# Two-layer hybrid backbone on 8 cores: RMSNorms moved into the phases without their closing barrier, gate weights loaded through the weight slots, two attention copies given to ScalarE

## The chip, the cores and the metric

The kernel runs on all 8 cores of one Trainium2 chip. Every core runs the same program on its own tokens: two context sequences of 256 tokens and one latent sequence of 1024, 1536 tokens in all. The metric is the device time in microseconds (us) of the slowest core, from its first to its last instruction and what lies around that. Nothing is exchanged between the cores.

## What is computed

Two layers, each a modulated RMSNorm, one wide input projection split over three token mixers, a gated merge, and a SwiGLU feed-forward part (FFN) behind a second modulated RMSNorm. Cut to what the change touches:

```
h = _rmsnorm(x, norm1_g) * (1 + scale1) + shift1
z = h @ w_in
qa, ka, va, qm, km, vm, om, gm, fu, bg = jnp.split(z, ...)
qa = _rmsnorm(qa.reshape(B, T, N_Q_HEADS, HEAD_DIM), q_norm_g)
ka = _rmsnorm(ka.reshape(B, T, N_KV_HEADS, HEAD_DIM), k_norm_g)
# latent tokens: qa = _rope_2d(qa), keys = [cached keys, _rope_2d(ka)]
attn = _attend(qa, keys, vals)
...
gm = gm + gate_b                         # the 16 gate columns of the mLSTM
hm, st_f, st_b = _mlstm_bidir(qm, km, vm, gm, st_fw, st_bw)
...
x = x + gate1 * (merged @ w_out)
h2 = _rmsnorm(x, norm2_g) * (1 + scale2) + shift2
fg, fv = jnp.split(h2 @ w_ffn_in, 2, axis=-1)
x = x + gate2 * ((silu(fg) * fv) @ w_ffn_out)
```

## The kernel before

The residual stream `xT` (float32) and its normalised copy `hT` (bf16) stay on chip as 128 channels by 8 blocks by 1536 tokens. A layer is a row of phases: `norm(l, 1)`, `attention_phase`, `mlstm_phase`, `fourier_phase`, `merge_phase`, and `ffn_phase`, which begins with `norm(l, 2)`.

There is no scheduler. Each engine runs its instructions in the order in which the Python code writes them, one queue for each of PE, ACT, DVE, POOL and SP. A small helper keeps for every named tile who wrote and who read it last, and puts the needed semaphore waits ahead of an instruction. `P.barrier()` makes PE, ACT, DVE and SP wait until all that was issued so far is done; POOL, which issues the weight loads, takes no part, and neither do the weight slots' own semaphores.

**Weight slots.** Weights go through four slots `wb0` to `wb3`, handed out in rotation by `wslot()`. A load into a slot waits for the last matmul that read it, and loads are issued in program order from POOL's queue. In layer 0 the attention phase also streams 20 slabs of the modulation weights `w_ada` through the four slots; the last three of them are used at the phase's very end.

**`norm`.** 24 squares on ACT (L1362), each followed by a matmul with a matrix of ones (L1364), then for each of the three 512-token blocks: a square root on ACT (L1374), a reciprocal on DVE (L1377), and 8 pairs of a multiply on DVE (L1381, into `ntmp`) and a scale-and-shift on ACT (L1383, into `hT`). A barrier ends it.

**Attention, first part.** After loads of the cached keys (`kc`) and values (`vcs`) on SP's queue, the cached keys are doubled (`kdup`, DVE L1126), transposed on PE (L1117) and copied to `kT2` (DVE L1120). Then 12 token tiles of 128 go through a pipeline of two stages, written in the order stageA(0), stageA(1), stageB(0), stageA(2), stageB(1) and so on. stageA(t) has 16 projection matmuls of 512 columns (L1138, L1142), then on ACT the value copy (L1146) and two squares (L1159, L1161), on DVE the sum over each head (L1165), the square root on ACT (L1168), and on DVE reciprocal, four multiplies and, for the 8 latent tiles (4 to 11), six rotary operations (L1207 to L1217). For the 4 context tiles an ACT cast (L1195) stands in place of the rotary operations. It ends with the doubling of the keys into `kdup` (DVE L1221). stageB(t) transposes queries (PE L1231) and keys (PE L1117) and copies them to `qT` (ACT L1234) and `kT2` (DVE L1120, in `ktranspose`). A barrier, and then the softmax part follows.

**mLSTM, first part.** 96 matmuls on the slab `w_in[1024:1536]` (L674), each group copied by ACT (L678) for a convolution on DVE (from L681), then a barrier. After it SP loads the 16 gate columns (`wg_raw`), DVE clears and fills two small weight tiles `wgi` and `wgf` (L711 to L714), and PE runs 48 gate matmuls (L722). The initial states `C0s` are loaded by SP at the phase's start and cast by DVE (L659).

**FFN.** For each of 22 hidden blocks and each of the three token blocks, 8 + 8 matmuls (L598, L602) into two PSUM banks, a SiLU on ACT (L609) and a multiply on DVE (L611). Token block 0 comes first, then 1, then 2. PSUM has 8 banks, handed out in rotation by `bank()`.

## Time and profile before

| what | value |
|---|---|
| median of the runs | 2974.76 us |
| the runs | 2972.14 and 2977.39 us |
| the profiled execution, its own time | 2976.82 us |
| its span on the slowest core (core 2) | 2975.3 us |
| PE matmul busy | 2111.2 us, 71% of the span |
| DVE, ACT busy | 1071.2 us (36%), 984.7 us (33%) |
| the four norms, first square to barrier | some 50 to 55 us each |

The profile is one execution on the slowest core; its own time is 1.5 us more than its span and 2.1 us above the median. In its rows a time is counted from the span's start. A busy engine in the table is one that executes; what an edit is worth has to be read from the stretch in which it lies, from which engine the others wait for there.

### The profile page before, as it was taken

Reading aid. Unit: us, or ns where it says so; the run is one execution under the profiler, and the core shown is the slowest. Engines: PE = TensorE matmul, PEld = TensorE weight load, DVE = VectorE, ACT = ScalarE, POOL = GpSimd, SP = SyncE. Lnnn points to the kernel's source line nnn. Section 1 sums busy time; section 2 is a strip of 40 time slices with the busy share of each in tenths; the row PEclk is TensorE's granted clock in tenths of the full one; section 3 lists DMA queues with packets and bytes.
Section 4 is the critical chain, followed back from the end, with each engine's and each line's share of the span. In section 5 each row is a group of like instructions: output and inputs, shape, how many; then the busy total and the mean of one; then the engine's idle time right before and its main releaser. Section 6 shows DMA issues by size and latency. Waiting matters only on the chain.

```text
span 2975.3 us, 34653 instructions; the slowest of 8 cores (2950.0 to 2975.3 us)
## 1 busy us (share of the span) xinstructions
PE 2111.2 (71%) x10681; PEld 964.8 (32%) x10832; DVE 1071.2 (36%) x2206; ACT 984.7 (33%) x1974; POOL 148.9 (5%) x167
## 2 busy tenths in 40 slices
PE   3364885356638994999974598635663899499997
PEld 3122442122213441444431244212221344144444
DVE  1472013445533444121125711444563344412112
ACT  1522752345522214111024276234552221411100
POOL 1001000000001110000000000000000111000000
PEclk9585557555569996999986755755556899699999
DMA  8309551000006352334530100100000635133352
GB/s 173 60 8 147 82 71 26 15 4 1 1 14 71 33 69 27 43 43 44 49 57 22 22 1 3 16 15 4 1 1 15 71 33 74 22 43 50 37 49 85
DMA packets 204676, 119.04 MB, mean 40 GB/s; under 512 B 103056, under 2 KB 199184, under 8 KB 204496
## 3 DMA queue, kind: packets, MB, share of 16 engines
q0 software_dynamic: 191792, 98.94, 26.9%
q1 hardware_dynamic: 12704, 17.87, 1.9%
q8 instruction: 92, 1.51, 0.2%
q14 instruction: 88, 0.72, 0.1%
HBM read 206.80 MB, written 8.92 MB: 73 GB/s over the span
## 4 chain that ended last, share of the span: by engine, by line
PE 57%; DVE 16%; ACT 13%; issue 7%; DMA 6%; DVEq 1%; ACTq 0%; POOL 0%; SPq 0%; another core or an unknown queue 0%; POOLq 0%
PE bank L536 8%; PE bank L598 8%; PE bank L602 8%; PE bank L624 8%; PE bank L1275 5%; PE bank L875 3%; PE bank L565 3%; PE bank L528 3%; PE bank L1299 3%; ACT hT_u L1383 3%; DVE ptm_u L971 2%; DMA xtmp_u<-xin 2%; DMA wb_u<-w_ada 2%; PE bank L737 1%; DVE nrs_u L1377 1%
## 5 line engine op out<-in xcount | busy, mean ns | idle before, releaser
L598 PE MATMUL bank<-hT_u,wb_u 128*128 128x512 bf16 x1034 | 250.5, 382 | 76.4 <-ACT hT_u L1383 74.9
L536 PE MATMUL bank<-hT_u,wb_u 128*128 128x512 bf16 x1130 | 259.2, 383 | 6.9 <-DMA wb_u<-w_in 5.8
L602 PE MATMUL bank<-hT_u,wb_u 128*128 128x512 bf16 x1034 | 247.8, 380 | 1.2
L1281 ACT ACTIVATE PT_u<-bank 128x512 bf16<-128x512 f32 x352 | 209.8, 597 | 86.2 <-PE bank L1275 60.0
L624 PE MATMUL bank<-hid_u,wb_u 128*128 128x512 bf16 x1036 | 227.2, 379 | 1.1
L611 DVE TENSOR_TENSOR hid_u<-bank,fsl_u 128x512 bf16<-128x512 f32 x132 | 91.3, 692 | 374.6 <-ACT fsl_u L609 374.6
L609 ACT ACTIVATE fsl_u<-bank 128x512 bf16<-128x512 f32 x132 | 78.8, 597 | 369.0 <-PE bank L602 369.0
L990 PE MATMUL bank<-Vm_u,ptm_u 128*128 128x65 bf16 x672 | 79.2, 234 | 135.0 <-DVE ptm_u L975 52.4
L1275 PE MATMUL bank<-qT_u,kT_u 64*128 64x512 bf16 (+1 forms) x384 | 162.4, 559 | 11.8 <-ACT PT_u L1281 6.1
L598 PEld LDWEIGHTS bank<-hT_u,wb_u 128*128 128x128 bf16 x1056 | 103.8, 98 | 201.9 <-issue 79.2
L971 DVE TENSOR_TENSOR ptm_u<-bank,wt_u 128x512 bf16<-128x512 f32 (+3 forms) x256 | 128.2, 506 | 110.2 <-ACT wt_u L966 44.9
L540 ACT ACTIVATE sg_u<-bank 128x512 f32<-128x512 f32 x144 | 86.0, 597 | 239.0 <-PE bank L536 238.1
L536 PEld LDWEIGHTS bank<-hT_u,wb_u 128*128 128x128 bf16 x1152 | 113.6, 99 | 146.2 <-issue 13.0
L602 PEld LDWEIGHTS bank<-hT_u,wb_u 128*128 128x128 bf16 x1056 | 103.6, 98 | 125.4 <-issue 1.4
L624 PEld LDWEIGHTS bank<-hid_u,wb_u 128*128 128x128 bf16 x1056 | 103.3, 98 | 124.6
L1362 ACT ACTIVATE nsq_u<-xT_u 128x512 bf16<-128x512 f32 x96 | 56.4, 624 | 230.8 <-DVE xT_u L628 114.2
L941 PE MATMUL bank<-qkmT_u 64*128 64x512 bf16 (+3 forms) x256 | 116.9, 458 | 0.0
L990 PEld LDWEIGHTS bank<-Vm_u,ptm_u 128*128 128x128 bf16 x672 | 45.0, 114 | 217.4 <-issue 214.4
L966 ACT ACTIVATE wt_u<-bank,gtok_u 128x128 bf16<-128x128 f32 (+3 forms) x192 | 99.3, 527 | 41.1 <-DVE ptm_u L971 28.0
L628 DVE SCALAR_TENSOR_TENSOR xT_u<-bank,modT_u,xT_u 128x512 f32<-128x512 f32 x48 | 36.0, 751 | 190.4 <-PE bank L624 190.4
L875 PE MATMUL bank<-Agt_u,sel_u 64*128 64x512 f32 (+1 forms) x128 | 98.9, 900 | 7.3 <-ACT wt_u L966 7.2
L1306 DVE RECIPROCAL rden_u<-bank 128x2 f32<-128x2 f32 (+1 forms) x64 | 11.3, 176 | 253.3 <-PE bank L1299 253.3
(201 smaller groups left out, 2750.5 us busy)
## 6 DMA issues: line engine op xcount, KB each, us to landing
wb_u<-w_ada POOLq DMA_DIRECT2D x24, 1024.0 KB, 24.3
wb_u<-w_f POOLq DMA_DIRECT2D x44, 512.0 KB, 7.4
wb_u<-w_in POOLq DMA_DIRECT2D x48, 256.0 KB, 6.7
wb_u<-w_f POOLq DMA_DIRECT2D x16, 704.0 KB, 7.6
wb_u<-w_in POOLq DMA_DIRECT2D x8, 1024.0 KB, 9.0
wb_u<-c_dft1k POOLq DMA_DIRECT2D x8, 1024.0 KB, 10.2
xtmp_u<-xin SPq DMA_DIRECT2D x12, 512.0 KB, 7.6
y<-yst_u SPq DMA_DIRECT2D x12, 512.0 KB, 2.7
```

Of the source, the lines that this page charges most:

```text
L536: P.op("pe", lambda e, bk=bk, k=k, gi=gi, tok=tok, gv=gv: e.matmul(bk[:], lhsT=gv[:, k, gi * 128:(gi + 1) * 128], rhs=self.hT[:, k, tok], ...
L598: P.op("pe", lambda e, bg=bg, k=k, jj=jj, tok=tok, wv=wv: e.matmul(bg[:], lhsT=wv[:, k, jj * 128:(jj + 1) * 128], rhs=self.hT[:, k, tok], ...
L602: P.op("pe", lambda e, bv=bv, k=k, jj=jj, tok=tok, wv=wv: e.matmul(bv[:], lhsT=wv[:, k, 256 + jj * 128:256 + (jj + 1) * 128], rhs=self.hT[ ...
L611: P.op("dve", lambda e, s_=s_, bv=bv, j=j, tok=tok: e.tensor_tensor(out=hid[:, j, tok], in0=bv[:], in1=s_[:], op=ALU.mult), reads=[rbv, rs ...
L624: P.op("pe", lambda e, bk=bk, k=k, tok=tok, wv=wv: e.matmul(bk[:], lhsT=wv[:, k, :], rhs=hid[:, k, tok], start=(k == 0), stop=(k == 21)), ...
L875: P.op("pe", lambda e, bk=bk, pc=pc, ri=ri, s0=s0, pw=pw: e.matmul(bk[:, 0:pw], lhsT=self.sel[0:64, ri, :], rhs=Agt[0:64, s0 + pc * pw:s0 ...
L941: P.op("pe", lambda e, sbk=sbk, n=n, hp=hp, pr=pr, s0=s0, sc=sc, c0=c0, c1=c1: e.matmul(sbk[:, 0:n], lhsT=qkmT[hp:hp + 64, 2 + pr, s0 + sc ...
L966: P.op("act", lambda e, W=W, x0=x0, x1=x1, c0=c0, pc=pc, ab_=ab_, a_s=a_s: e.activation(out=W[:, x0 - c0:x1 - c0], in_=ab_[:, x0 - pc * 51 ...
L971: P.op("dve", lambda e, pt=pt, sbk=sbk, W=W, n=n: e.tensor_tensor(out=pt[:, 0:n], in0=sbk[:, 0:n], in1=W[:, 0:n], op=ALU.mult), reads=[rsb ...
L990: P.op("pe", lambda e, ab2=ab2, col=col, pt=pt, lt=lt, c0=c0, stile=stile, h=h, last=last: e.matmul(ab2[:, col:col + 65], lhsT=pt[:, lt * ...
L1275: P.op("pe", lambda e, sbk=sbk, u=u, sc=sc, g=g, pb=pb, lh=lh, LB=LB, k0=k0, q0=q0: e.matmul(sbk[:, u * LB:(u + 1) * LB], lhsT=kT2[pb:pb + ...
L1281: P.op("act", lambda e, pt=pt, sbk=sbk, sc0=sc0, per=per, LB=LB: e.activation(out=pt[:, sc0:sc0 + per, 0:LB], in_=sbk[:, 0:per * LB].rearr ...
```

## The change

It does four things. The barrier at the end of `norm` goes, for both norms, and the call moves: `norm(l, 1)` to the start of `attention_phase`, after its long-lived tiles have their room, and `norm(l, 2)` into `ffn_phase` after the room for `hid` and `fsl` is taken. The gate weights are loaded by POOL into a pinned weight slot at the start of `mlstm_phase`, ahead of the slab for L674, and DVE lays them out there at once. The copy into `kT2` goes from DVE to ACT. The doubling of the keys in stageA goes from DVE to ACT (that of the cached keys stays on DVE). In the rows of the changed kernel the attention's lines stand 2 lower than before.

```diff
     def layer(self, l):
-        self.norm(l, 1)
...
     def ffn_phase(self, l):
-        self.norm(l, 2)
         with contextlib.ExitStack() as ph:
             hid = sb(ph, "hid", [128, 22, T], BF16)
             sl = [sb(ph, "fsl%d" % i, [128, 512], BF16) for i in range(2)]
+            self.norm(l, 2, barrier=False)
...
     def mlstm_phase(self, l):
+            wgs, rwgs = self.wslot(pin=True)
+            wg_raw = wgs[:, 0:128].rearrange("p (k c) -> p k c", c=16)
+            wgi = wgs[:, 128:640].rearrange("p (k c) -> p k c", c=64)
+            wgf = wgs[:, 640:1152].rearrange("p (k c) -> p k c", c=64)
+            P.dma("pool", wg_raw, self.w_in[l, :, 2048:2064].rearrange("(k p) c -> p k c", p=128),
+                  writes=[rwgs], sem="d_" + rwgs)
+            P.op("dve", lambda e: e.memset(wgs[:, 128:1152], 0.0), reads=[rwgs], writes=[rwgs])
+            for (dst, c0_, src0) in [(wgi, 0, 0), (wgi, 32, 8), (wgf, 0, 4), (wgf, 32, 12)]:
+                P.op("dve", lambda e, dst=dst, c0_=c0_, src0=src0: e.tensor_copy(
+                    out=dst[:, :, c0_:c0_ + 4], in_=wg_raw[:, :, src0:src0 + 4]),
+                    reads=[rwgs], writes=[rwgs])
...
-                P.dma("sp", wg_raw[:], self.w_in[l, :, 2048:2064].rearrange("(k p) c -> p k c", p=128),
-                      writes=["wg_raw"], sem="d_wg")
-                P.op("dve", lambda e: e.memset(wgi[:], 0.0), writes=["wgi"])
-                P.op("dve", lambda e: e.memset(wgf[:], 0.0), writes=["wgf"])
...
+                self.unpin(rwgs)
...
     def attention_phase(self, l):
+            self.norm(l, 1, barrier=False)
             P.op("dve", lambda e: e.memset(Vaug[:, :, :, 64:65], 1.0), writes=["Vaug%d" % i for i in range(14)])
...
-                    P.op("dve", lambda e, tbv=tbv, kcols=kcols: e.tensor_copy(out=kT2[:, :, kcols], in_=tbv[:, 0:4, :]),
+                    P.op("act", lambda e, tbv=tbv, kcols=kcols: e.copy(out=kT2[:, :, kcols], in_=tbv[:, 0:4, :]),
...
-                    P.op("dve", lambda e, kd=kd, qr=qr: e.tensor_copy(
+                    P.op("act", lambda e, kd=kd, qr=qr: e.copy(
                         out=kd[:], in_=qr[:, 512:768].rearrange("p (h d) -> p h d", d=64).unsqueeze(2).to_broadcast([128, 4, 2, 64])),
...
-    def norm(self, l, which):
+    def norm(self, l, which, barrier=True):
...
-            P.barrier()
+            if barrier:
+                P.barrier()
```

**ACT's queue at a latent tile.** Before, from a tile's square root (`ssq`) to the next tile's squares (`sqqk`):

```order
L1168 ACTIVATE ssq1_u45<-ssq1_u45,pv_u3 128x12
L1234 COPY qT_u29<-bank5 128x4x128
L1146 CAST Vaug_u31<-bank0 128x4x64
L1159 ACTIVATE sqqk0_u36<-bank7 128x512
L1161 ACTIVATE sqqk0_u36<-bank0 128x256
```

The same place after the change:

```order
L1166 ACTIVATE ssq1_u45<-ssq1_u45,pv_u3 128x12
L1219 COPY kdup1_u43<-qkr1_u41 128x512
L1232 COPY qT_u22<-bank5 128x4x128
L1118 COPY kT2_u23<-bank6 128x4x128
L1144 CAST Vaug_u24<-bank0 128x4x64
L1157 ACTIVATE sqqk0_u36<-bank7 128x512
L1159 ACTIVATE sqqk0_u36<-bank0 128x256
```

The doubling `kdup1`, which reads the tile's rotated keys `qkr1`, and the copy of the earlier tile's keys into `kT2` now stand between the square root and the next tile's squares.

**DVE's queue where the first norm meets the attention phase.** Before:

```order
L1377 RECIPROCAL nrs_u<-nrs_u 128x512
L1381 TENSOR_TENSOR ntmp_u<-xT_u,nrs_u 128x512 x8
L1087 MEMSET Vaug_u 128x56
L1126 CAST kdup_u<-kc_u 128x512
L1120 COPY kT_u<-bank 128x4x128
L1126 CAST kdup_u<-kc_u 128x512
L1120 COPY kT_u<-bank 128x4x128
L1165 TENSOR_REDUCE ssq_u<-sqqk_u 128x12
```

After:

```order
L1375 RECIPROCAL nrs_u<-nrs_u 128x512
L1379 TENSOR_TENSOR ntmp_u<-xT_u,nrs_u 128x512 x8
L1085 MEMSET Vaug_u 128x56
L1124 CAST kdup_u<-kc_u 128x512 x2
L1163 TENSOR_REDUCE ssq_u<-sqqk_u 128x12
```

Both doublings of the cached keys still stand behind the norm's last multiply, and on PE their transposes still stand ahead of the first projection matmul; the `kT2` copies have left this queue.

**POOL's queue at the start of layer 0's mLSTM,** behind the last `w_ada` slab:

```order
 L132 DMA wb_u<-w_in 128x8x512 x2
 L132 DMA wb_u<-w_ada 128x8x512 x20
+L132 DMA wb_u<-w_in 128x8x16
 L132 DMA wb_u<-w_in 128x8x512 x2
 L132 DMA wb_u<-w_in 128x8x256
```

The gate columns take the slot that the first 512-column slab (the one for L674) had; each load behind them takes a slot that is one later in the rotation.

## Rows read from the trace of the kernel before

**Rows 1.** The page, the chain that ended last, by engine.

```profile
PE 57%; DVE 16%; ACT 13%; issue 7%; DMA 6%; DVEq 1%; ACTq 0%; POOL 0%; SPq 0%; another core or an unknown queue 0%; POOLq 0%
```

**Rows 2.** Windows, layer 0's tiles: us; busy PE, PEld, DVE, ACT, POOL; clock, DMA, GB/s.

```profile
123.50:235.00 111.50, 62.78 (x290) 28.41 (x296) 74.77 (x149) 29.25 (x70) 1.76 (x2) 0.82 0.14 26
```

**Rows 3.** Timeline of DVE, one latent tile: start, us, instruction, [idle before, releaser].

```profile
182.42 0.94 DVE L1165 TENSOR_REDUCE ssq_u<-sqqk_u 128x12 f32<-128x768 f32 x1
...
189.77 0.56 DVE L1217 TENSOR_TENSOR qkr_u<-rta_u,rtb_u 128x384 bf16<-128x384 f32 x1
190.43 0.29 DVE L1221 COPY kdup_u<-qkr_u 128x512 bf16<-128x512 bf16 x1
190.64 0.42 DVE L1120 COPY kT_u<-bank 128x512 bf16<-128x512 bf16 x1
190.97 0.94 DVE L1165 TENSOR_REDUCE ssq_u<-sqqk_u 128x12 f32<-128x768 f32 x1
```

**Rows 4.** Timeline of ACT beside it.

```profile
187.93 0.38 ACT L1146 CAST Vaug_u<-bank 128x256 bf16<-128x256 f32 x1 [3.70 <-PE bank L1142]
...
188.90 0.38 ACT L1161 ACTIVATE sqqk_u<-bank 128x256 f32<-128x256 f32 x1
```

**Rows 5.** Timeline of ACT, a context tile.

```profile
147.45 0.83 ACT L1195 CAST qkr_u<-qkn_u 128x768 bf16<-128x768 f32 x1 [3.07 <-DVE qkn_u L1187]
148.19 0.58 ACT L1234 COPY qT_u<-bank 128x512 bf16<-128x512 bf16 x1
148.67 0.38 ACT L1146 CAST Vaug_u<-bank 128x256 bf16<-128x256 f32 x1
```

**Rows 6.** The page's groups, the norm's squares: out<-in xcount | busy us, mean ns.

```profile
L1362 ACT ACTIVATE nsq_u<-xT_u 128x512 bf16<-128x512 f32 x96 | 56.4, 624 | 230.8 <-DVE xT_u L628 114.2
```

**Rows 7.** Timeline from layer 0's norm into the attention phase.

```profile
121.77 0.69 DVE L1381 TENSOR_TENSOR ntmp_u<-xT_u,nrs_u 128x512 f32<-128x512 f32 x1 [0.21 <-ACT hT_u L1383]
...
127.00 0.43 DVE L1126 CAST kdup_u<-kc_u 128x512 bf16<-128x512 f32 x1 [3.01 <-DMA kc_u<-ck]
...
129.54 3.08 PE L1138 MATMUL bank<-wb_u,hT_u 128*128 128x512 bf16 x8
```

**Rows 8.** Timeline from layer 0's second norm into the FFN.

```profile
1162.88 1.72 ACT L1383 ACTIVATE hT_u<-ntmp_u,modT_u,modd_u 128x512 bf16<-128x512 f32 x2 [0.39 <-ACT hT_u L1383]
...
1181.60 7.16 ACT L1383 ACTIVATE hT_u<-ntmp_u,modT_u,modd_u 128x512 bf16<-128x512 f32 x8 [4.35 <-DVE ntmp_u L1381]
...
1189.15 1.01 PE L598 MATMUL bank<-hT_u,wb_u 128*128 128x512 bf16 x2 [37.63 <-ACT hT_u L1383]
...
1194.73 1.89 PE L598 MATMUL bank<-hT_u,wb_u 128*128 128x512 bf16 x8
...
1198.18 1.89 PE L598 MATMUL bank<-hT_u,wb_u 128*128 128x512 bf16 x8
```

**Rows 9.** Timeline around the gate weights, layer 0 and layer 1.

```profile
483.94 0.37 SPq L132 DMA_DIRECT2D wg_raw_u<-w_in  x1
488.15 8.10 PE L722 MATMUL bank<-hT_u,wgi_u 128*64 128x512 bf16 x24 [31.48 <-DVE wgi_u L714]
...
1898.06 0.37 SPq L132 DMA_DIRECT2D wg_raw_u<-w_in  x1
1900.98 8.24 PE L722 MATMUL bank<-hT_u,wgi_u 128*64 128x512 bf16 x24 [27.00 <-DVE wgf_u L714]
```

**Rows 10.** Slab loads before layer 0's mLSTM (issued 411.4, then 429.4), and what follows.

```profile
DMA to landing us min/median/max: 9.5/9.5/9.5
...
DMA to landing us min/median/max: 13.7/13.7/13.7
...
433.18 20.20 PE L674 MATMUL bank<-hT_u,wb_u 128*128 128x512 bf16 x86 [1.78 <-DVE Vm_u L649]
439.72 0.58 ACT L678 COPY pre_u<-bank 128x512 f32<-128x512 f32 x1 [1.14 <-PE bank L674]
445.15 1.01 DVE L681 TENSOR_SCALAR cvb_u<-pre_u,pv_u 128x1536 f32<-128x1536 f32 x1
```

More of the change, by code:

```diff
@@ L390, in layer @@
     def layer(self, l):
-        self.norm(l, 1)
-        self.tap("hT%d" % l, self.hT[:, :, 0:512], "hT0", BF16)
-        if self.stop_after == "norm1_%d" % l:
-            return True
         with contextlib.ExitStack() as lay:
@@ L705, in mlstm_phase @@
                 t2 = sb(sub, "t2", [64, T], F32)
-                wg_raw = sb(sub, "wg_raw", [128, 8, 16], F32)
-                wgi = sb(sub, "wgi", [128, 8, 64], BF16)
-                wgf = sb(sub, "wgf", [128, 8, 64], BF16)
-                P.dma("sp", wg_raw[:], self.w_in[l, :, 2048:2064].rearrange("(k p) c -> p k c", p=128),
-                      writes=["wg_raw"], sem="d_wg")
-                P.op("dve", lambda e: e.memset(wgi[:], 0.0), writes=["wgi"])
-                P.op("dve", lambda e: e.memset(wgf[:], 0.0), writes=["wgf"])
-                for (dst, rd_, c0_, src0) in [(wgi, "wgi", 0, 0), (wgi, "wgi", 32, 8), (wgf, "wgf", 0, 4), (wgf, "wgf", 32, 12)]:
-                    P.op("dve", lambda e, dst=dst, c0_=c0_, src0=src0: e.tensor_copy(
-                        out=dst[:, :, c0_:c0_ + 4], in_=wg_raw[:, :, src0:src0 + 4]),
-                        reads=["wg_raw"], writes=[rd_])
-                for (wg, rwg, gt, rgt, bcol) in [(wgi, "wgi", gi, "gi", 0), (wgf, "wgf", gf, "gf", 1)]:
+                for (wg, rwg, gt, rgt, bcol) in [(wgi, rwgs, gi, "gi", 0), (wgf, rwgs, gf, "gf", 1)]:
                     for nt in range(NT):
```

## The prediction

> **What bounds the kernel now.** I first read the chain of waits for the whole program: 57% of it is PE, 16% DVE, 13% ACT [rows 1]. So it is a kernel with several stages, each with its own limit, and the change touches four of them. For those I read the timelines, and ask of each which engine the others wait for.
>
> The twelve tiles of the attention's first part are a stage of their own, 111.5 us in layer 0, of which DVE is busy 74.8, PE 62.8 and ACT 29.3 [rows 2]. A latent tile shows the pattern: from one head sum (L1165) on DVE at 182.42 to the next at 190.97 are 8.55 us, and DVE goes from one operation to the next nearly without a gap [rows 3]. The next tile's squares on ACT were ready at 188.90 + 0.38 = 189.28, before the last rotary operation ended at 190.33 [rows 3, 4]. So DVE sets the pace there, and ACT works ahead of it. In a context tile ACT casts the keys only when DVE has ended, and then goes on to the next squares; there the two engines already take turns [rows 5].
>
> At the norms PE waits: 37.6 us before the FFN's first matmul [rows 8]. In the mLSTM PE waits for the gate weights behind a barrier [rows 9].
>
> **The two copies.** DVE loses the doubling and the `kT2` copy, which with the gap between them hold it from 190.33 (end of L1217) to 190.97, 0.64 us [rows 3]. On ACT they now stand ahead of the next tile's squares, and the first of them reads what the last rotary operation writes. ACT's queue is in order, so value copy and squares can no longer run ahead. Count from the end E of the last rotary operation to the next head sum. ACT starts some 0.10 later, as casts behind DVE do. The doubling is 512 bf16 elements from SBUF; no such operation is on ACT now. The nearest row is the norm's square of 512 elements at 0.62 [rows 6]; since ACT operations overlap by some 0.1 (a 0.58 copy is followed after 148.67 - 148.19 = 0.48 [rows 5]), I take 0.50 from start to start. Then the query copy 0.48, the `kT2` copy 0.48 like it, and from the value copy's start to the end of the squares 189.28 - 187.93 = 1.35 [rows 4], and 0.10 to DVE: 3.01 us against 0.64. That is 2.37 us for every latent tile that follows a latent tile, 7 in a layer: 16.6 us. DVE now idles 3 us in each, and the tile takes 10.9 us.
>
> Context tiles: from the cast's start to the value copy are 148.67 - 147.45 = 1.22 us now [rows 5]. The doubling reads the cast's result, so it starts 0.92 after the cast's start, and 0.50 + 0.48 + 0.48 later the value copy starts: 2.38, or 1.16 more. The head sum of tiles 2, 3 and 4 gets this, that of tile 1 only the doubling, 0.68: 4.2 us. At the end the last doubling and four copies stand in one row on ACT, about 0.8 us later than now. Together 21.6 us a layer, **43.2 us** in two. The bounds: if the doubling takes 0.26 from start to start (as a 256-element copy) it is 38, if it takes the 0.83 of the context cast, 50. PE is no limit: its 62.8 us in 12 tiles are 5.2 a tile [rows 2], against a period of 10.9.
>
> The Trainium skill (ScalarE: Activation LUTs, Rules for kernel authors) says that simple element-wise work belongs on VectorE, which is up to about 3 times faster in bf16. The trace agrees in the size for the doubling, 0.29 on DVE against the 0.62 of the nearest ACT row. By the execution times alone the move would add work to the engine that has room, and cost nothing; the sum above comes from the order, which the rule doesn't speak of.
>
> **The first norm.** One might hope that the projection of block 0 starts while blocks 1 and 2 are normalised. The order says no: PE's transposes of the cached keys stand ahead of it, and their doublings stand on DVE behind the norm's last multiply. What goes is the barrier and the load behind it. Now the multiply ends at 122.46, the doubling waits 3.0 us for its load and starts at 127.00, and the first projection at 129.54 [rows 7]. After it: `kc` is there since long, memset and doublings follow at once, then two short transpose groups, some 1.7 us: PE starts at 124.1, 5.4 us earlier. Layer 1 is the same code: **-10.8 us** (bounds -8 and -11). The `kT2` copies of this part now wait on ACT behind the norm's last shift, under the 16 projection matmuls that ACT awaits anyway.
>
> **The second norm.** Block 0 of `hT` is complete at 1162.88 + 1.72 = 1164.60, block 2 at 1188.76; PE started at 1189.15 [rows 8]. The weights are in their slots. So groups 0 and 1 (16 matmuls each) run under the norm, and at 1189 PE starts with what began at 1198.18: 9.03 us. But the first group of the three takes 1194.73 - 1189.15 = 5.58 us and the second 3.45, because PE comes from idleness [rows 8]. After the change PE again idles, some 6 us, between group 1 and the end of block 2, and I take it that group 2 starts slow: 9.03 - 2.13 + some 0.2 of matmuls already at speed = 7.1 us, twice: **-14.2 us**. Bounds: -18.1 if it stays at speed, -12 if groups behind suffer too. SiLU and multiply of groups 0 and 1 wait on ACT and DVE behind the norm; with 8 banks PE doesn't need their release before group 4, by when they are done.
>
> **The gate weights.** The load on SP after the barrier goes, and PE's gate matmuls start when the barrier opens: 488.15 - 483.94 = 4.2 us in layer 0 and 1900.98 - 1898.06 = 2.9 in layer 1 [rows 9]: **-7.1 us**. The memset and four small copies move to the phase's start, where DVE waits for loads anyway.
>
> But in POOL's order the gate columns come first. In layer 0 they take the slot that is free at 411.4, and the slab for L674 takes the next, free only when the phase's last `w_ada` slabs are used: issued at 429.4, where today's next slab landed after 13.7 us [rows 10]. It lands at 443.1 and PE starts L674 there instead of at 433.18. The convolution on DVE started at 445.15, 4.85 after ACT's third copy ended (440.30), for other reasons [rows 10]. From PE's start to that copy's end are 7.1 us, so it starts at 443.3 + 7.1 + 0.1 = 450.5: **+5.3 us**. Bounds: nearly nothing, +1, if it lands after 9.5 us like the load before it, +10 if nothing is hidden. In layer 1 no `w_ada` stream is in the way.
>
> **The sum.** 43.2 - 10.8 - 14.2 - 7.1 + 5.3 = +16.4 us. On the profiled execution's own 2976.82 that is 2993.2; it was 2.1 us above the median of the runs, so I forecast 2974.76 + 16.4 = **2991 us**, 0.6% slower. A measurement of this kernel can tell about 2% from no change, so this lies within it.
>
> **Rivals.** (a) *The copies relieve DVE.* DVE sets the latent tiles' pace, and ACT is idle three quarters of that stage [rows 2]. If the squares could still run ahead, each of 14 latent intervals would be shorter by the two copies (190.97 - 190.43 = 0.54): -7.6 - 10.8 - 14.2 - 7.1 + 5.3 = -34.4, 2940 us, 1.2% faster. Against it stands ACT's order. The net is zero where a latent interval costs 1.2 us instead of 2.37 (43.2 - 14 x 2.37 = 10.0 for the rest, and 26.8 = 10.0 + 14 x 1.2). Chance 7%. The Trainium skill (Perfetto Trace Analysis, Optimizing Scalar/DVE Operations) says that where DVE is saturated, moving work to Scalar may pay; this rival is what that would give here.
>
> (b) *The low corner*: the doubling as short as its bound, PE at speed in the FFN, the slab in time: 38 - 11 - 18 - 7 + 1 = +3, 2978 us. Chance 10%, in the range.
>
> (c) *PE falls into the turn-taking too, and it is clearly slower.* stageB's key transposes wait for the doubling on ACT, and the matmuls of the tile after next stand behind them. If those 5.2 us a tile were no longer hidden, 22 intervals would give 114 us, 3105 us with the rest. It decides where PE needs more than about 10.9 us for a tile's 16 matmuls; at its slow level it needs under 7 (twice the 3.45 of a group [rows 8]). Chance 3%.
>
> (d) *The norms' overlap isn't there*, because a wait I haven't seen holds PE until the norm's end: 14.2 less gained, 3005 us. Chance 5%, in the range.
>
> **How the numbers follow.** The forecast has 75%, and 2991 is its time. The ends: the favourable bounds sum to 38 - 11 - 18.1 - 7.1 + 1 = +3 and the unfavourable to 50 - 8 - 12 - 5 + 10 = +35. With 2 to 3 us of scatter between runs the range is 2972 to 3010; (a) and (c) are left out. Faster by over 2% has 1%, slower by over 2% 3%, and 96% lies within.
>
> **What would show it.** In the changed profile's latent tiles DVE waits some 2.9 us for ACT's squares before each head sum, which lie 10.9 us apart, and the twelve tiles take some 22 us more. PE's first FFN matmul stands before the norm's end, its third group right behind. L674 in layer 0 starts after waiting for a `w_in` load. The forecast is wrong if ACT's squares are still ready before the rotary operations end, or if PE's granted clock in the stages behind takes another level for hundreds of us; no row says that it would.

## The result: 0.8% slower, where 0.6% was forecast

The changed kernel takes 2994.59 us (median of its runs) against 2977.03 us for the kernel before in runs on the same chips. The ratio is 1.0076, with a 95% interval from 1.0049 to 1.0103: 15 to 31 us slower, and by the 2% bound the same. The forecast was 2991 us in a range from 2972 to 3010. The executions below 3000 us, nine before and ten after, have medians of 2972.81 and 2993.06 us, 20.3 us apart. The medians given with the runs include executions in which the cores of one die ran some per cent longer at a lower clock, the ratios leave out all but the mildest of these, and rows are read on a core that is not among them. Where median and ratio don't agree both are given.

Two rows of the changed kernel's page: the chain that ended last [rows 1], and one of the costliest groups, the FFN's first matmuls (busy us, mean ns | idle before them and its releaser):

```profile
PE 57%; DVE 16%; ACT 14%; issue 7%; DMA 6%; DVEq 1%; ACTq 1%; POOL 0%; SPq 0%; POOLq 0%
...
L594 PE MATMUL bank<-hT_u,wb_u 128*128 128x512 bf16 x1056 | 259.3, 390 | 52.0 <-ACT hT_u L1381 52.0
```

The whole looks as before. A change that gives and takes in the same program can't be read from such shares; the stages have to be laid side by side.

**The twelve tiles of layer 0** (windows; us; busy PE, PEld, DVE, ACT, POOL; clock, DMA, GB/s), from the norm's end to the first score matmul:

```profile
123.20:252.50 129.30, 71.24 (x296) 30.54 (x296) 67.11 (x123) 43.22 (x98) 1.76 (x2) 0.75 0.14 25
```

Before they were 111.5 us with DVE busy for 74.8 and ACT for 29.3 [rows 2]. Now DVE works 8 us less, ACT 14 us more, and the stage takes 18 us longer although it no longer holds the 3 us load of the cached keys. DVE is busy for 52% of it, ACT for 33%: neither is full. That is the sign of two engines that take turns.

The timeline shows the turns. First DVE in one latent tile, then ACT beside it (start, us, [idle before, releaser]):

```profile
176.19 0.95 DVE L1163 TENSOR_REDUCE ssq_u<-sqqk_u 128x12 f32<-128x768 f32 x1 [3.03 <-ACT sqqk_u L1159]
...
183.62 0.56 DVE L1215 TENSOR_TENSOR qkr_u<-rta_u,rtb_u 128x384 bf16<-128x384 f32 x1
187.21 0.95 DVE L1163 TENSOR_REDUCE ssq_u<-sqqk_u 128x12 f32<-128x768 f32 x1 [3.03 <-ACT sqqk_u L1159]
```

```profile
184.27 0.62 ACT L1219 COPY kdup_u<-qkr_u 128x512 bf16<-128x512 bf16 x1 [6.73 <-DVE qkr_u L1215]
184.79 0.58 ACT L1232 COPY qT_u<-bank 128x512 bf16<-128x512 bf16 x1
185.27 0.59 ACT L1118 COPY kT_u<-bank 128x512 bf16<-128x512 bf16 x1
185.75 0.39 ACT L1144 CAST Vaug_u<-bank 128x256 bf16<-128x256 f32 x1
186.01 0.62 ACT L1157 ACTIVATE sqqk_u<-bank 128x512 f32<-128x512 f32 x1
186.73 0.38 ACT L1159 ACTIVATE sqqk_u<-bank 128x256 f32<-128x256 f32 x1
```

DVE ends its last rotary operation at 183.62 + 0.56 = 184.18 and then waits 3.03 us, where it had two copies and no wait before [rows 3]. ACT has waited 6.73 us for that same rotary operation, because the doubling (L1219) is at the head of its queue, and only then does five more things, the squares last. Before, the squares were ready before the rotary ended [rows 4]. The head sums are 11.02 us apart, against 8.55.

**The entries into the phases.** From the first norm into the attention of layer 0:

```profile
122.45 0.69 DVE L1379 TENSOR_TENSOR ntmp_u<-xT_u,nrs_u 128x512 f32<-128x512 f32 x1 [0.21 <-ACT hT_u L1381]
123.12 0.53 DVE L1124 CAST kdup_u<-kc_u 128x512 bf16<-128x512 f32 x1
...
123.80 1.01 PE L1115 MATMUL bank<-identb_u,kdup_u 128*128 128x128 bf16 x8 [36.58 <-DVE kdup_u L1124]
...
124.60 1.91 PE L1136 MATMUL bank<-wb_u,hT_u 128*128 128x512 bf16 x4
```

The doubling of the cached keys follows the multiply at once; the wait of 3 us for their load is gone [rows 7]. And PE around the second norm (one row is 8 of a group's 16 matmuls):

```profile
1181.44 3.57 PE L594 MATMUL bank<-hT_u,wb_u 128*128 128x512 bf16 x8 [12.93 <-ACT hT_u L1381]
...
1193.52 3.42 PE L594 MATMUL bank<-hT_u,wb_u 128*128 128x512 bf16 x8 [6.02 <-ACT hT_u L1381]
...
1205.95 3.57 PE L594 MATMUL bank<-hT_u,wb_u 128*128 128x512 bf16 x8 [7.28 <-ACT hT_u L1381]
...
1211.54 1.89 PE L594 MATMUL bank<-hT_u,wb_u 128*128 128x512 bf16 x8
```

Two groups lie under the norm, the third begins when block 2 is complete, and it does start slow: 1211.54 - 1205.95 = 5.59 us where a later group takes 3.45, just like the first group before [rows 8].

**The mLSTM of layer 0**: the slab loads on POOL's queue, the projection, its first convolution, and the gate matmuls:

```profile
447.32 0.87 POOL L132 DMA_DIRECT2D wb_u<-w_in  x1 [16.62 <-PE bank L353]
...
461.08 11.10 PE L681 MATMUL bank<-hT_u,wb_u 128*128 128x512 bf16 x39 [11.80 <-DMA wb_u<-w_in]
...
469.09 0.59 ACT L685 COPY pre_u<-bank 128x512 f32<-128x512 f32 x1 [1.14 <-PE bank L681]
469.78 1.02 DVE L688 TENSOR_SCALAR cvb_u<-pre_u,pv_u 128x1536 f32<-128x1536 f32 x1 [6.75 <-ACT pre_u L685]
...
508.79 1.46 PE L718 MATMUL bank<-hT_u,wb_u 128*64 128x512 bf16 x3 [24.30 <-DVE qkmT_u L703]
```

PE waits 11.80 us for the slab, issued at 447.32 when the phase's modulation slabs gave their slot back, and landing 13.6 us later. Before, the first convolution did not wait for the slab. It stood in DVE's queue right behind the cast of the initial states, which waited for their own load; these are the "other reasons" that the prediction leaves unnamed [rows 10]:

```profile
445.01 0.23 DVE L659 CAST C_u<-C0s_u 128x130 bf16<-128x130 f32 x1 [2.00 <-DMA C0s_u<-stC]
```

The gate matmuls start when the last convolution's result is scaled; the load that held them [rows 9] is gone.

### The profile page after: what moved, and what is told of

Its sections match the earlier page's. It is cut to its first block, busy times and chain, and to the rows that moved or that the text cites. A ratio compares the mean times of both kernels' runs of the same rounds, so it can differ in the third digit from the quotient of the medians.

```text
span 2986.9 us, 34752 instructions; the slowest of 8 cores (2964.8 to 2986.9 us)
## 1 busy us (share of the span) xinstructions
PE 2150.5 (72%) x10832; PEld 968.0 (32%) x10832; DVE 1055.0 (35%) x2152; ACT 1011.9 (34%) x2026; POOL 151.5 (5%) x169
## 4 chain that ended last, share of the span: by engine, by line
PE 57%; DVE 16%; ACT 14%; issue 7%; DMA 6%; DVEq 1%; ACTq 1%; POOL 0%; SPq 0%; POOLq 0%
PE bank L532 8%; PE bank L620 8%; PE bank L594 8%; PE bank L598 7%; PE bank L1273 5%; PE bank L872 3%; PE bank L561 3%; PE bank L524 3%; PE bank L1297 2%; ACT hT_u L1381 2%; DVE ptm_u L968 2%; DMA wb_u<-w_ada 2%; DMA xtmp_u<-xin 2%; PE bank L734 1%; DVE nrs_u L1375 1%
## 5 line engine op out<-in xcount | busy, mean ns | idle before, releaser
L594 PE MATMUL bank<-hT_u,wb_u 128*128 128x512 bf16 x1056 | 259.3, 390 | 52.0 <-ACT hT_u L1381 52.0
L532 PE MATMUL bank<-hT_u,wb_u 128*128 128x512 bf16 x1152 | 260.2, 383 | 2.1 <-DMA wb_u<-w_in 2.1
L598 PE MATMUL bank<-hT_u,wb_u 128*128 128x512 bf16 x1056 | 252.4, 382 | 0.0
L594 PEld LDWEIGHTS bank<-hT_u,wb_u 128*128 128x128 bf16 x1056 | 104.8, 100 | 183.7 <-issue 64.8
## 6 DMA issues: line engine op xcount, KB each, us to landing
wb_u<-w_in POOLq DMA_DIRECT2D x8, 1024.0 KB, 11.8
```

Source lines behind the costliest of these rows:

```text
L532: P.op("pe", lambda e, bk=bk, k=k, gi=gi, tok=tok, gv=gv: e.matmul(bk[:], lhsT=gv[:, k, gi * 128:(gi + 1) * 128], rhs=self.hT[:, k, tok], ...
L594: P.op("pe", lambda e, bg=bg, k=k, jj=jj, tok=tok, wv=wv: e.matmul(bg[:], lhsT=wv[:, k, jj * 128:(jj + 1) * 128], rhs=self.hT[:, k, tok], ...
L598: P.op("pe", lambda e, bv=bv, k=k, jj=jj, tok=tok, wv=wv: e.matmul(bv[:], lhsT=wv[:, k, 256 + jj * 128:256 + (jj + 1) * 128], rhs=self.hT[ ...
```

## The experiments

Five questions: do the parts add up (four runs), is it the order on ACT or its time (one), which of the two copies is it (two), what is the late slab (one), and can the overlap of the norms be made worth more (three). In the runs that change the kernel before, everything else is as before. The medians of the kernel before in their sessions were 2973.76, 2973.62 and 2971.83 us.

**Both copies back on VectorE**, in the changed kernel:

```
-    P.op("act", lambda e, tbv=tbv, kcols=kcols: e.copy(out=kT2[:, :, kcols], in_=tbv[:, 0:4, :]),
+    P.op("dve", lambda e, tbv=tbv, kcols=kcols: e.tensor_copy(out=kT2[:, :, kcols], in_=tbv[:, 0:4, :]),
...
-    P.op("act", lambda e, kd=kd, qr=qr: e.copy(
+    P.op("dve", lambda e, kd=kd, qr=qr: e.tensor_copy(
         out=kd[:], in_=qr[:, 512:768].rearrange("p (h d) -> p h d", d=64).unsqueeze(2).to_broadcast([128, 4, 2, 64])),
```

> The changed kernel with the key doubling and the kT2 copy back on VectorE, all else of the change kept. My theory (the copies cost 21 to 22 us a layer through ScalarE's order): about 43 us less than the changed kernel, 25 us less than the kernel before, about 2950 us, ratio to before 0.991; latent head sums again 8.5 us apart. Rival (the copies cost little, the loss is elsewhere): within 10 us of the changed kernel, 2985 to 2995 us. Rival (the copies relieve VectorE): slower than the changed kernel.

2952.51 us, ratio 0.9923 (0.9906 to 0.9941): 42 us less than the changed kernel by the medians, 45 by the ratios. The seven latent intervals of layer 0 took 60.42 us (head sums from 161.91 to 222.33), 60.38 before and 77.12 with the whole change. So what the rest of the change gains is there, 21 us by the medians and 23 by the ratio where the other terms of the prediction sum to 26.8, and the two copies alone turn it into a loss.

**The copies alone**: the same two lines changed the other way in the kernel before.

> The kernel before with only the two copies moved to ScalarE. My theory: +43 us, about 3018 us, ratio 1.0145, and the twelve tiles 22 us longer in each layer. Rival (the copies relieve VectorE): 2967 us, 0.997. If the parts of the change don't add up because they depend on each other, this and the run with the copies put back disagree by over 8 us.

3014.90 us, ratio 1.0132 (1.0107 to 1.0156): 41 us more by the medians, 39 by the ratio. Its latent head sums show the same wait as the changed kernel's:

```profile
188.91 0.95 DVE L1165 TENSOR_REDUCE ssq_u<-sqqk_u 128x12 f32<-128x768 f32 x1 [3.03 <-ACT sqqk_u L1161]
```

42 or 45 us by taking the copies out and 41 or 39 by putting them in, with 5 us and more of uncertainty in each ratio: no dependence on the rest of the change shows.

**The two norms alone**: in the kernel before, both calls moved behind the buffers of the next phase, without their barrier.

```
-        self.norm(l, 1)
...
+            self.norm(l, 1, barrier=False)
...
-        self.norm(l, 2)
...
+            self.norm(l, 2, barrier=False)
```

> The kernel before with only the two norms moved into the phases behind them, without their barriers. My theory: -10.8 us of the first norms and -14.2 us of the second, 25 us together, about 2950 us, ratio 0.9916. Rival (the norms' overlap is worth only the barrier, which the load hides): -5 us or less, ratio 0.998 or more.

2969.83 us median, ratio 0.9950 with a wide interval (0.9912 to 0.9988); the six shortest of the twelve executions lie between 2947.65 and 2951.26 us, some 24 us below the median of the kernel before. The forecast's 25 us (0.9916) lie in the interval, at its lower end, and the six agree with it; the ratio alone would not exclude a gain of 4 us.

**The gate weights alone**, in the kernel before.

```
+            wgs, rwgs = self.wslot(pin=True)
...
+            P.dma("pool", wg_raw, self.w_in[l, :, 2048:2064].rearrange("(k p) c -> p k c", p=128),
+                  writes=[rwgs], sem="d_" + rwgs)
...
-                P.dma("sp", wg_raw[:], self.w_in[l, :, 2048:2064].rearrange("(k p) c -> p k c", p=128),
-                      writes=["wg_raw"], sem="d_wg")
...
+                self.unpin(rwgs)
```

> The kernel before with only the gate weights loaded early into a weight slot. My theory: the gate matmuls win 4.2 and 2.9 us, the slab behind the gate columns costs 5 to 7 us in layer 0, so -2 to 0 us, ratio 0.999 to 1.000, with the first convolution of layer 0 some 5 to 7 us later than before and its gate matmuls 1 to 3 us later. Rival (the late slab of the changed kernel comes from another part of the change): -7 us and a first convolution of layer 0 as early as before, ratio 0.9975.

2975.74 us, ratio 1.0000 (0.9987 to 1.0014). Two effects that cancel, and the trace has both. The last modulation matmuls, and the projection behind them:

```profile
432.76 0.99 PE L353 MATMUL bank<-scT_u,wb_u 128*128 128x2 bf16 x32 [0.49 <-DVE modT_u L360]
446.96 9.31 PE L682 MATMUL bank<-hT_u,wb_u 128*128 128x512 bf16 x32 [13.21 <-DMA wb_u<-w_in]
```

The first convolution starts 22.4 us behind the modulation's last group (the last 32 matmuls of L353), against 14.7 before, 7.7 us later; from there to the gate matmuls are 39.4 us against 43.0, 3.6 less, and in layer 1 39.3 against 41.7, 2.4 less. These effects sum to +1.7 us, within what the ratio leaves open. The late slab is the gate change's own doing, not the norms' or the copies'.

**The order on ScalarE.** Both copies stay on ScalarE, but the doubling of a tile is issued when the next tile's squares have been:

```
-                    P.op("act", lambda e, kd=kd, qr=qr: e.copy(
-                        out=kd[:], in_=qr[:, 512:768].rearrange("p (h d) -> p h d", d=64).unsqueeze(2).to_broadcast([128, 4, 2, 64])),
-                        reads=[rqr], writes=[rkd])
+                    pend.append((kd, rkd, qr, rqr))
...
                     P.op("act", lambda e, sqt=sqt, bkv=bkv: e.activation(out=sqt[:, 512:768], in_=bkv[:, 0:256], func=AF.Square),
                          reads=[rkv], writes=[rsq])
+                    double()
```

> The changed kernel, both copies still on ScalarE, but each tile's doubling is issued behind the next tile's squares instead of ahead of them. My theory (it is the order on ScalarE, not its time): the squares run ahead again, latent head sums lie about 8.0 us apart, and the run takes 45 to 51 us less than the changed kernel: 2944 to 2950 us, ratio to before 0.990 to 0.992. Rival (ScalarE's own time for the two copies is the cost): within 10 us of the changed kernel, 2985 to 2995 us.

2945.65 us, ratio 0.9909 (0.9895 to 0.9923): 49 us less than the changed kernel, by the place of one instruction per tile. ACT does the same work:

```profile
166.52 0.60 ACT L1166 ACTIVATE sqqk_u<-bank 128x512 f32<-128x512 f32 x1
167.22 0.38 ACT L1168 ACTIVATE sqqk_u<-bank 128x256 f32<-128x256 f32 x1
169.85 0.62 ACT L1134 COPY kdup_u<-qkr_u 128x512 bf16<-128x512 bf16 x1 [2.25 <-DVE qkr_u L1225]
```

The squares are done at 167.60, and it is now the doubling that waits for the rotary. The head sums on DVE:

```profile
169.68 0.94 DVE L1173 TENSOR_REDUCE ssq_u<-sqqk_u 128x12 f32<-128x768 f32 x1
...
178.46 0.95 DVE L1173 TENSOR_REDUCE ssq_u<-sqqk_u 128x12 f32<-128x768 f32 x1 [0.81 <-ACT sqqk_u L1168]
186.29 0.95 DVE L1173 TENSOR_REDUCE ssq_u<-sqqk_u 128x12 f32<-128x768 f32 x1
```

Where DVE doesn't wait, a latent interval is 7.83 to 7.90 us, 0.7 shorter than before the change: the relief of VectorE that rival (a) spoke of is real once the order allows it. In 2 of 7 intervals a wait of 0.81 or 1.10 us comes back, and its source isn't ACT's order. ACT itself waits there for PE, whose projection of that tile was slow:

```profile
177.01 0.37 ACT L1153 CAST Vaug_u<-bank 128x256 bf16<-128x256 f32 x1 [5.03 <-PE bank L1149]
...
170.99 3.62 PE L1145 MATMUL bank<-wb_u,hT_u 128*128 128x512 bf16 x8
174.40 2.52 PE L1149 MATMUL bank<-wb_u,hT_u 128*128 128x512 bf16 x8
```

From its first start to its last end are 5.93 us, where two runs of eight at full speed take 1.72 + 1.89 = 3.61 (1173.13 to 1174.85 and on, in the second norm's rows below); at a pace below 8 us PE's slow tiles begin to show. The mean of the 7 intervals is (218.79 - 161.78) / 7 = 8.14 us.

**Only the doubling on ScalarE**: the first line of the first experiment's diff.

> The changed kernel with the kT2 copy back on VectorE and only the doubling on ScalarE. My theory (the doubling reads the last rotary operation's result and holds the squares behind it): from the end of a rotary to the next head sum about 2.5 us, 30 to 35 us of the 43 remain, about 2983 us, ratio 1.003. Rival (both copies cost alike): 2972 us, ratio 1.000.

2983.49 us, ratio 1.0039 (1.0005 to 1.0073), 31 us above the run with both copies back by the medians, 34 by the ratios. DVE's wait, with its `kT2` copy ahead of it:

```profile
181.84 0.56 DVE L1215 TENSOR_TENSOR qkr_u<-rta_u,rtb_u 128x384 bf16<-128x384 f32 x1
182.31 0.42 DVE L1118 COPY kT_u<-bank 128x512 bf16<-128x512 bf16 x1
184.93 0.95 DVE L1163 TENSOR_REDUCE ssq_u<-sqqk_u 128x12 f32<-128x768 f32 x1 [2.21 <-ACT sqqk_u L1159]
```

From the rotary's end at 181.84 + 0.56 to the head sum are 2.53 us; 2.5 was expected.

**Only the `kT2` copy on ScalarE**: the second part of that diff.

> The changed kernel with the doubling back on VectorE and only the kT2 copy on ScalarE. My theory (its input is ready early, so it holds nothing back): as fast as with both copies back or up to 4 us faster, 2946 to 2953 us, ratio 0.991 to 0.993, the squares ready before the rotary ends. Rival (both copies cost alike): 2972 us, ratio 1.000.

2944.60 us, ratio 0.9909 (0.9895 to 0.9923): faster than with both back by 8 us in the medians and 4 in the ratios, whose intervals overlap. The traces lie between: from the first norm's first reciprocal to the first score matmul are 142.3 and 142.5 us in the two layers, against 145.0 and 145.3, together 5.4 us less. DVE goes from the rotary through the doubling to the head sum without a wait:

```profile
177.64 0.56 DVE L1215 TENSOR_TENSOR qkr_u<-rta_u,rtb_u 128x384 bf16<-128x384 f32 x1
178.31 0.29 DVE L1219 COPY kdup_u<-qkr_u 128x512 bf16<-128x512 bf16 x1
178.52 0.95 DVE L1163 TENSOR_REDUCE ssq_u<-sqqk_u 128x12 f32<-128x768 f32 x1
```

So of two copies of the same size and on the same engine one costs some 31 us and the other earns some 5. Together they cost 42: once the doubling holds the queue, the `kT2` copy stands in the wait too. The latent head sums are 10.5 us apart with the doubling alone on ScalarE and 11.0 with both.

**The slab first**: in the changed kernel, the load of the projection's slab issued ahead of the gate columns.

```
+            w, rw = self.wslot()
+            wv = w[:, 0:4096].rearrange("p (k c) -> p k c", c=512)
+            P.dma("pool", wv, self.w_in[l, :, 1024:1536].rearrange("(k p) c -> p k c", p=128),
+                  writes=[rw], sem="d_" + rw)
             wgs, rwgs = self.wslot(pin=True)
```

> The changed kernel with the slab of the mLSTM's first projection issued ahead of the gate columns on the POOL queue. My theory (the late slab is the order on that queue): the first convolution of layer 0 stands 5 to 7 us nearer to the last matmul of the modulation weights, the run 5 to 7 us less than the changed kernel, 2988 us, ratio 1.0055. Rival (the slab is late because the slots are, whichever is issued first): no difference, 2994 us.

2984.15 us, ratio 1.0039 (1.0025 to 1.0052), 10 us less than the changed kernel. PE no longer waits for the slab, but for the phase's first memset, as before [rows 10]:

```profile
448.56 12.73 PE L681 MATMUL bank<-hT_u,wb_u 128*128 128x512 bf16 x47 [1.78 <-DVE Vm_u L645]
```

On the two cores shown the convolution starts 13.4 us behind the last modulation group instead of 21.5: 8.1 us. This distance differs much between the cores of one execution: 15.5 to 22.0 us with the whole change, 10.8 to 13.4 here and 11.2 to 14.9 before, with means of 18.4, 12.1 and 13.0. By the means the order on POOL's queue is worth 6.3 us. What is missing to 10 I can't place; it is within what the two intervals leave open.

**Keys first.** From here on the base is the changed kernel with the doubling on VectorE and the slab first. The cached keys' part is put into the middle of the first norm (with its `kT2` copies on VectorE), so that PE's queue is free for tile 0 when block 0 is ready:

```
+                def cached():
+                    for c in range(2):
...
+                        ktranspose(kd, rkd, slice(512 + c * 128, 512 + (c + 1) * 128), eng="dve")
+
+                self.norm(l, 1, barrier=False, mid=cached)
```

with `mid` called between the norm's squares and its square roots, which now stand together.

> The changed kernel with the doubling back on VectorE, the slab first on POOL's queue, and the cached keys' doublings, transposes and kT2 copies put between the first norm's squares and its square roots. From the run with only the kT2 copy on ScalarE (2945 us) and 8 us for the slab: 2937 us without the last step. My theory: PE can now project tiles 0 and 1 while blocks 1 and 2 are normalised, so that ScalarE finds tile 0 ready when the norm ends: 5 to 8 us a layer, 2921 to 2927 us, ratio 0.984. Rival (the overlap is taken back because VectorE and ScalarE set the pace of all that follows): 2937 us, ratio 0.988.

Ratio 0.9804 (0.9787 to 0.9820), from executions of 2912.94 to 2914.28 us (the median of all is 2968.94). That is some 7 us better than the near end of my 2921 to 2927. I had counted the wait for tile 0's projection, and had no price for something else that the edit does: the square roots now stand together, in all four norms and in the two runs behind this one as well. In the changed kernel each block's square root stands on ACT behind the shifts of the block before, and DVE waits for it; in the run with both steps it doesn't:

```profile
1181.97 3.35 DVE L1375 RECIPROCAL nrs_u<-nrs_u 128x512 f32<-128x512 f32 x1 [1.69 <-ACT nrs_u L1372]
```

```profile
1135.53 3.35 DVE L1409 RECIPROCAL nrs_u<-nrs_u 128x512 f32<-128x512 f32 x1 [19.37 <-ACT nrs_u L1400]
...
1145.88 3.34 DVE L1409 RECIPROCAL nrs_u<-nrs_u 128x512 f32<-128x512 f32 x1
```

The reciprocals of two blocks were 12.08 us apart and are now 10.35. With two such distances in a norm that is 3.4 us, in four norms some 14. No run has the square roots together and nothing else, so this price is read from the traces. The next run's attention phase separates the two for the first norm: it has the square roots together and the keys in their old place, and takes 138.9 us from the norm's first reciprocal to the first score matmul, against 142.3 in the run with only the `kT2` copy on ScalarE.

**FFN blocks under the norm.** Instead, three groups of block 0 and three of block 1 are issued in the middle of the second norm, their evictions one block later:

```
+            def behind(nt):
+                while pend:
+                    evict(pend.pop(0))
+                if nt < 2:
+                    for j in range(3):
+                        pend.append(mms(j, nt))
+
+            self.norm(l, 2, barrier=False, behind=behind)
```

> The same as the run with keys first but without that step, and instead the first three FFN groups of blocks 0 and 1 (six instead of two) put under the second norm, their SiLU and multiply behind the next block's shifts. Four more groups of 3.45 us, less some 2 us by which six evictions delay the norm's end: 11 us a layer, 22 in two, 2915 us, ratio 0.981. Rival (PE comes out of the norm slow whatever it did there, and the evictions cost what they save): 2930 us, 0.986.

No ratio came of this run: of its four executions one can be compared, at 2907.79 us (the median is 2975.17). Expected was 2915. Some 14 of the 29 us below the reckoned base of 2937 are the square roots', so the FFN blocks gave nearer 15 than the expected 22; one execution is little to go by, and the next run holds the same step.

**Both.**

> Both steps together. If they add up: 2901 us, ratio 0.976, 2.4% faster than before. If the one uses what the other saved (they lie in different stages, so I don't expect it): 2915 us, 0.981.

2898.85 us, ratio 0.9754 (0.9740 to 0.9769): 2.5% faster than before, the best of this study, and 15 us below the executions with keys first. That this meets the 2901 is in part luck: the square roots' 14 us were not in it, and the FFN blocks were reckoned 7 us too high. The entry into the attention, on PE:

```profile
100.58 3.46 PE L1166 MATMUL bank<-wb_u,hT_u 128*128 128x512 bf16 x8 [11.98 <-ACT hT_u L1415]
...
107.33 1.89 PE L1170 MATMUL bank<-wb_u,hT_u 128*128 128x512 bf16 x8
```

Tiles 0 and 1 (four rows of eight matmuls) are projected under the norm. From the norm's first reciprocal to the first score matmul are 133.1 us. Of the 9.2 us below the 142.3 of the run with only the `kT2` copy on ScalarE, 3.4 are the square roots' and 5.8 the keys', inside the expected 5 to 8. And the second norm:

```profile
1147.38 3.57 PE L597 MATMUL bank<-hT_u,wb_u 128*128 128x512 bf16 x8 [13.22 <-ACT hT_u L1415]
...
1173.13 1.89 PE L597 MATMUL bank<-hT_u,wb_u 128*128 128x512 bf16 x8 [2.76 <-ACT hT_u L1415]
1174.85 1.89 PE L601 MATMUL bank<-hT_u,wb_u 128*128 128x512 bf16 x8
```

Six groups lie ahead of 1170.4, PE waits only 2.76 us for block 2, and group 6 starts at full speed (in layer 1 it doesn't, see the last section). The price is on the other side: the evictions stand ahead of the last block, whose reciprocal starts at 1161.59, 15.7 us behind the one before instead of 10.35.

## Why the prediction was right, point by point

The stages are measured in the two traces between marks that bound them; "run" is what an experiment showed.

| term | predicted | layer 0 | layer 1 | sum | run |
|---|---|---|---|---|---|
| copies to ScalarE | +43.2 | +22.4 | +21.2 | +43.6 | +42 to +45 (taken out), +39 to +41 (alone) |
| first norm | -10.8 | -5.6 | -4.8 | -10.4 | with the second: -24 |
| second norm | -14.2 | -6.9 | -6.2 | -13.1 | |
| gate matmuls | -7.1 | -4.0 | -2.7 | -6.7 | with the slab: 0 |
| late slab | +5.3 | +6.8 | | +6.8 | -10 (slab first) |
| all | +16.4 | | | +20.2 | +17.6 (medians), +20.3 (medians below 3000 us), +22.6 (ratio) |

The marks: for the copies from the first projection to the first score matmul; for the first norm from its first reciprocal to the first projection; for the second from its first reciprocal to the next layer's first reciprocal, in layer 1 to the FFN's last SiLU multiply; for the gates from the first convolution to the first gate matmul; for the slab from the last modulation group to the first convolution.

**The two copies.** The head sums of layer 0 divide the 22.4 us. The four intervals up to tile 4 grew from 29.00 to 33.32 us, 4.3 where the prediction had 4.2. The seven latent ones grew from 60.38 to 77.12, 16.7 where it had 16.6; the distance from the rotary's end to the head sum was 3.03 against 3.01. The tail grew by 0.7 against 0.8. Not foreseen are 0.6 us ahead of the first head sum: PE's first projection starts slower, and the `kT2` copies of the cached keys are not the reason, since ACT waits 4.41 us for PE there. That the sum could be made so closely has one reason: every operation of the new order already had a row nearby, and only the doubling's had to be chosen (0.50 from start to start; it was 184.79 - 184.27 = 0.52).

The Trainium skill (ScalarE: Activation LUTs, Rules for kernel authors) wants element-wise work on VectorE. The runs agree with it for the doubling and disagree for the `kT2` copy, and in neither case because of the speed of an engine: the doubling moved behind the squares is worth as much on ScalarE as it was on VectorE, and the `kT2` copy pays on ScalarE although it takes 0.59 us there against 0.42.

**Rival (a)**, the relief of VectorE, was given 7% for this kernel and didn't happen. Its mechanism exists, though: the deferred doubling gives it, with 7.83 to 7.90 us an interval against the 8.01 that the rival implied. The prediction named the squares' running ahead as its condition, and this run supplies that condition and nothing else.

**The norms.** Both terms came within 1.1 us of the sum. The step that looked weakest, that group 2 would start slow again after 6 us of idleness, held: 7.28 us of idleness and 5.59 us for the group. Rival (d) fell with the matmul at 1181.44. Rival (c) didn't come either: PE is busy for 71.24 of the tiles' 129.3 us, and DVE's wait in a latent tile is the 3.03 us that the sum over ACT's queue gives.

**The gate weights and the slab.** The issue came at the time foreseen (429.4 moved by the 17.9 us that everything was late there, 447.3), and so did the landing, 13.6 us later against 13.7. What was 1.5 us off is the step from PE's start to the convolution: taken as 7.1 us to the third copy's end and 0.1 behind it, measured 469.78 - 461.08 = 8.7. PE had stood idle for 11.8 us, and its first group was copied at 464.74, 3.66 us after its start and the second 2.62 us later; before, after short waits, these were 3.03 (433.18 to 436.21) and 1.78. The prediction had used this very effect in the FFN and didn't apply it here. That the 5.3 us meet the mean over the cores so closely (18.4 - 13.0 = 5.4, see the run with the slab first) is in part luck, since on the slowest core it was 6.8.

**What the sum doesn't hold.** The profiled execution of the changed kernel was only 11.6 us longer than that of the kernel before (2988.45 against 2976.82), not 20.2. It is the shortest of all the changed kernel's executions, 4.6 us below the 2993.06, and that of the kernel before lies 4.0 above its 2972.81. Some 6 us of the difference stand in one place, PE's waits for the first slabs of the merging of attention and mLSTM: 13.9 and 12.7 us in the two layers before, 10.7 and 9.9 after. The cores of one execution differ as much: from 11.0 to 13.9 us in layer 0 and from 9.7 to 12.7 in layer 1 before, from 10.7 to 11.9 and from 9.5 to 12.3 after. The core shown before is the highest of its eight in both layers. So this is the landing of the slabs, which scatters from core to core; why it does I haven't tried to find out.

The 6 us by which keys first gave more than the tiles (9.2 us a layer) and the slab (6.5) account for are found in the second norms: the square roots stand together there too, 3.4 us each.

The range has a small fault of its own: the bounds of the sum and 3 us of scatter give 2975 to 3013, not 2972 to 3010. The result lies in both.

## What to carry to other kernels

Before moving an operation to the engine that has room, write down what its queue holds behind it and when the moved operation's input is ready: one that reads the end of the other engine's chain must stand behind the work that the other engine waits for next. Two engines that are both half idle in a stage, each with one long wait per iteration, are the sign that they take turns. And when a load gets a place in a shared, in-order queue with few slots, the largest load with the earliest user goes first.

Removing a barrier gives only what the order behind it allows. Here the bare removal gave some 24 us. Putting independent work into the opened place, with the square roots together, took the base from the 2937 us that I reckon for it to 2899; some 14 of these 38 us are the square roots'. An edit that makes room for another one can have a price of its own: compare the queues before and after it, and run it alone.

## What the runs showed of the hardware that I had not expected

**After a gap of some 3 us PE came out at full speed in some cases and slowly in others.** Windows over groups of 16 FFN matmuls (us; busy PE, PEld, DVE, ACT, POOL; clock, DMA, GB/s), in the changed kernel after an idle time of 7.28 us, and in the one with both steps after 2.76 us:

```profile
1205.90:1211.50 5.60, 5.55 (x16) 2.10 (x17) 1.29 (x2) 2.29 (x3) 0.00 (x0) 0.61 0.00 0
```

```profile
1173.10:1176.60 3.50, 3.47 (x17) 1.61 (x18) 2.07 (x3) 1.45 (x3) 0.00 (x0) 1.00 0.00 0
```

The mean granted clock of 0.61 is a mix of the two levels, 1.2 and 2.4 GHz; the 1.00 is the upper one. But layer 1 of the same trace has the same gap behind the same six groups, and there the group takes 2549.76 - 2544.95 = 4.81 us:

```profile
2544.95 3.25 PE L597 MATMUL bank<-hT_u,wb_u 128*128 128x512 bf16 x8 [2.77 <-ACT hT_u L1415]
...
2549.76 1.89 PE L597 MATMUL bank<-hT_u,wb_u 128*128 128x512 bf16 x8
```

Over the 8 cores and 2 layers of this trace the gap is 2.8 to 3.4 us; behind it the group takes 3.45 us in 10 cases and 4.8 to 5.1 in the other 6. So filling the idle time paid for the matmuls moved, and in part of the cases also for the 2.1 us of a slow start. What decides between the two these runs don't show: a gap of 2.77 us behind the same six groups had both outcomes.

**A change of ACT's table costs 1.3 us here and no more.** The changed kernel has it right between the norm's last shifts and the first SiLU:

```profile
1198.64 7.16 ACT L1381 ACTIVATE hT_u<-ntmp_u,modT_u,modd_u 128x512 bf16<-128x512 f32 x8 [4.70 <-DVE ntmp_u L1379]
1205.82 1.28 ACT L605 ACT_TABLE_LOAD   x1
1207.11 1.08 ACT L605 ACTIVATE fsl_u<-bank 128x512 bf16<-128x512 f32 x2
```

The shifts end at 1205.80, and SiLU starts at 1207.11. All 19 table loads of this trace take 1.28 us, and the next operation starts within 0.02 us behind them. The Trainium skill (ScalarE: Activation LUTs, What ACT_TABLE_LOAD costs) has the same 1.28 us for the load and 1.38 us for a drain, 2.66 us together. This trace shows the load and no drain. PE doesn't wait for it at this place: all 52.0 us of idle time before L594 are waits for `hT`.
